# Four unrolled FFN loops become hardware loops, one on each of four instruction streams

## What was changed

The loop over `i` runs four times and covers two FFN steps a turn, steps 1 to 8 on TensorE. Before, Python writes out its body four times on each stream. After, the body stands once on each stream, and the engine runs it four times, with a branch and with `i` in a register. The counts of the waits in the body that hold `i` (`6 * q + 3 * f + c - 2`, `Y_SET + at - 1` and so on), and the addresses of the loaded weight blocks, are then computed from the register; where `q` isn't a Python integer, `rest_waits` adds a semaphore increment behind a weight load's wait. GpSimd has no part in the FFN.

```diff
             gate_up(0, tail_of_c=True)
             pe.wait_ge(S["c_lo3"], 2 * TILES)
-            for i in range((FFQ - 3) // 2):
+            with pe.Fori(0, (FFQ - 3) // 2) as i:
                 for half in range(2):
                     gate_up(2 * i + 1 + half)
                     down(2 * i + half, half)
...
-            for i in range((FFQ - 3) // 2):
+            with act.Fori(0, (FFQ - 3) // 2) as i:
                 step(2 * i + 1, 1)
                 step(2 * i + 2, 0)
             step(FFQ - 2, 1)
...
-            for i in range((FFQ - 3) // 2):
+            with dve.Fori(0, (FFQ - 3) // 2) as i:
                 step(2 * i + 1, 1)
                 step(2 * i + 2, 0)
             step(FFQ - 2, 1)
...
-            for i in range((FFQ - 3) // 2):
+            with sp_.Fori(0, (FFQ - 3) // 2) as i:
                 for half in range(2):
                     q = 2 * i + 1 + half
                     for x in (4, 5):
```

## The program it belongs to

```python
def residual_tail(h, oa, ob, g_out_a, g_out_b, w_out, g_ffn, w_gate, w_up, w_down):
    mixed = jnp.concatenate([rmsnorm(oa, g_out_a), rmsnorm(ob, g_out_b)], axis=-1)
    h = h + mixed @ w_out
    u = rmsnorm(h, g_ffn)
    return h + (jax.nn.silu(u @ w_gate) * (u @ w_up)) @ w_down
```

## The kernel as it stood

| | before |
|---|---|
| time, median of 3 (range) | 1544.4 us (1543.35 to 1544.85) |
| the profiled execution | 1544.85 us, span 1543.1 us, granted TensorE clock 0.954 |
| PE (TensorE) busy | 1432.6 us, 93% of the span, 9041 matmuls |
| PEld (weight loads) busy | 1320.6 us, 86%, 9041 loads |
| DVE (VectorE), ACT (ScalarE), POOL (GpSimd) busy | 37%, 31%, 15% |
| instructions in all | 22490 |

### Profiler output for the unedited kernel

The page is one execution under the profiler, slowest core; times in us unless marked ns, Lnnn a source line. Parts: engine busy times, 40 slices in busy tenths (PEclk is TensorE's granted clock), DMA queues, the critical chain, the costliest instruction groups (busy, mean ns, idle before and its releaser), DMA issues.

```text
span 1543.1 us, 22490 instructions
## 1 busy us (share of the span) xinstructions
PE 1432.6 (93%) x9041; PEld 1320.6 (86%) x9041; DVE 566.4 (37%) x1366; ACT 475.6 (31%) x1044; POOL 229.2 (15%) x325
## 2 busy tenths in 40 slices
PE   5888899787999977899999999999999999999996
PEld 3777788765887755788899999999999999999996
DVE  6224453223122231444423333425243434335155
ACT  6224454145354465333421111121112111121103
POOL 2014444044343365000000000000000000000000
PEclk8899999889997988899999999999999999999998
DMA  7611111212111121310321112021111111120002
GB/s 188 107 31 52 32 40 39 85 36 67 67 39 32 65 90 61 135 42 33 95 82 42 42 42 68 16 69 41 55 42 42 42 42 42 41 69 14 28 1 113
DMA packets 104687, 87.34 MB, mean 57 GB/s; under 512 B 14336, under 2 KB 95328, under 8 KB 104072
## 3 DMA queue, kind: packets, MB, share of 16 engines
q1 hardware_dynamic: 104584, 85.91, 19.1%
HBM read 71.10 MB, written 14.89 MB: 56 GB/s over the span
## 4 chain that ended last, share of the span: by engine, by line
PE 84%; ACT 5%; DVE 3%; POOL 3%; DMA 3%; issue 2%; SPq 0%; ACTq 0%; DVEq 0%; POOLq 0%
PE ps L445 26%; PE ps L446 25%; PE ps L447 25%; PE ps L633 2%; PE ps L748 2%; ACT ph_x L1024 1%; DMA cb<-c_scratch 1%; ACT sp_x L1025 1%; POOL wo_lo L1647 1%; PE ps L645 1%; DMA out<-raw 1%; DMA out<-outb 1%; POOL pl_w L1662 1%; PE ps L604 1%; PE ps L564 1%
## 5 line engine op out<-in xcount | busy, mean ns | idle before, releaser
L1561 DVE TENSOR_TENSOR outs<-outs,ps 128x384 f32<-128x384 f32 (+1 forms) x264 | 134.5, 510 | 108.8 <-PE ps L447 108.8
L1546 DVE TENSOR_TENSOR gu<-ps,sg 128x384 f32<-128x384 f32 (+1 forms) x66 | 34.6, 524 | 237.8 <-PE ps L447 237.8
L1710 POOL TENSOR_TENSOR pl_x<-sp_x,ph_x 128x512 fp32r<-128x512 f32 (+5 forms) x120 | 100.8, 854 | 140.1 <-ACT sp_x L1025 138.9
L1183 ACT ACTIVATE h_hi<-gu 128x384 fp32r<-128x384 f32 (+1 forms) x66 | 32.9, 498 | 222.4 <-DVE gu L1546 222.4
L1024 ACT ACTIVATE ph_x<-ps,negc 128x512 fp32r<-128x512 f32 (+5 forms) x120 | 62.8, 523 | 74.6 <-PE ps L645 74.6
L445 PE MATMUL ps<-f_hi,ff0hi 128*128 128x384 f32 (+1 forms) x264 | 85.7, 325 | 0.0
L445 PE MATMUL ps<-f_hi,ff2hi 128*128 128x384 f32 (+1 forms) x264 | 85.6, 324 | 0.0
L445 PE MATMUL ps<-f_hi,ff1hi 128*128 128x384 f32 (+1 forms) x264 | 85.6, 324 | 0.0
L445 PE MATMUL ps<-f_hi,ff3hi 128*128 128x384 f32 (+1 forms) x264 | 85.6, 324 | 0.0
L446 PE MATMUL ps<-f_lo,ff0hi 128*128 128x384 f32 (+1 forms) x264 | 85.3, 323 | 0.0
L446 PE MATMUL ps<-f_lo,ff1hi 128*128 128x384 f32 (+1 forms) x264 | 85.2, 323 | 0.0
(11 more groups left out here) (287 smaller groups left out, 3849.4 us busy)
## 6 DMA issues: line engine op xcount, KB each, us to landing
raw<-in_w_gate SPq DMA_DIRECT2D x22, 512.0 KB, 5.4
raw<-in_w_up SPq DMA_DIRECT2D x22, 512.0 KB, 4.9
raw<-in_w_down SPq DMA_DIRECT2D x22, 512.0 KB, 4.0
raw<-in_w_in SPq DMA_DIRECT2D x14, 512.0 KB, 3.9
cb<-c_scratch SPq DMA_DIRECT2D x4, 1312.0 KB, 7.2
xt<-in_x_prompt SPq DMA_DIRECT2D x8, 512.0 KB, 4.1
out<-outb SPq DMA_DIRECT2D x16, 256.0 KB, 3.0
raw<-in_w_out SPq DMA_DIRECT2D x8, 512.0 KB, 3.9
```

Of the source, the lines that this page charges most:

```text
L1183: act.activation(h_hi[par][:, f, c0:c0 + n], gu[(f + c) % 2][:, 0:n], ACT.Copy).then_inc(S["g_hi"], 1)
L1546: dve.tensor_tensor(gu[(f + c) % 2][:, 0:n], bank(3 + c, n), sg[c][:, 0:n], ALU.mult)\
L1561: add = dve.tensor_tensor(y, y, bank(6 + o % 2, whole * P).rearrange("p (t m) -> p t m", t=whole), ALU.add)
L1710: pool.tensor_tensor(pl_x[at][0:rows, 0:n], sp_x[at][0:rows, 0:n], ph_x[at][0:rows, 0:n].bitcast(F32), ALU.subtract).then_inc(S["x_pl"], 1)
```

## Timing with the edit

Slower: a run takes 1.1% more time than it did.

| | before | after |
|---|---|---|
| time, median of 5 (range) | 1544.4 us (1542.56 to 1547.21) | 1562.73 us (1560.83 to 1565.28) |
| ratio to before, 95% interval | | 1.0113 [1.0089, 1.0139] |
| span of the profiled execution | 1543.1 us | 1558.6 us |

A forecast was written before the change was run, and what follows sets the result against it. The prediction took TensorE to bound the FFN and summed 1544.4 us + 8 us for three branches + 3 us for register-counted waits to about 1556 us, range 1546 to 1577, with a 0.83 chance of slower.

The forecast's parts named there:

- That TensorE bounds the stage: FFN: TensorE busy 100.00 us in 100 us, VectorE at 37%; whatever the change costs TensorE's stream is added to the end.
- That the start of the body is fetched again at each branch: Branch back, taken three times: 864 matmuls plus weight loads far exceed one 16 KB transfer, so TensorE runs dry; 8 us.
- The price of a branch: TensorE's loop branch: small load of 3.03 us less about 0.4 us of queued matmuls, 3 x 2.6 = 8 us.
- Register arithmetic in the waits: 288-row chunk of `down`: 0.1 us per pair of groups, four pairs a step, eight steps, adds 3 us.
- the wider chunks have slack: Chunks of `down` wider than 288 rows: register arithmetic between a wait and its add was given no cost.
- The way to no slowdown: Loop branch and waits: next body fetched ahead across the branch, register work hidden behind queued matmuls, leaving 1545 us.
- its two terms: TensorE's three branches back, 8 us, and register-counted waits in the 288-row chunk of `down`, 3 us.
- its upper end: Top of the range, 1577 us: allows for 0.5 us a pair of groups, or dearer branches.

## Review

### Why the prediction was right, and which of its steps missed

**The main cause.** Of the 18 us, 14 are lost at the three branches back of TensorE's loop, because the body's instructions have to be transferred again on every turn; the other 4 come from waits of VectorE in `down`. With only TensorE's stream as a loop the kernel took 1560.08 us (ratio 1.0106); with only the other three streams as loops 1546.37 us (ratio 1.0018). That it is the transfers is shown by moving the same loop within the instruction stream, with all else of the stage as it was. With 48 semaphore increments put at the start of TensorE's stream, so that the loop lies 48 instructions further on, the trace has no gap at a branch, 52 transfers on TensorE's instruction queue instead of 79, and a stage only 3.9 us longer than unrolled; the kernel took 1550.56 us (ratio 1.0051, with runs from 1544.55 to 1561.39). With 116 increments the trace has three gaps of 3.0 to 3.1 us again, 79 transfers and 1562.03 us (ratio 1.0112).

**That TensorE bounds the stage** and any gap there goes to the end: right. The differences of TensorE's blocks add up to 18.1 us, and the medians differ by 18.3 us.

**That the start of the body is fetched again at each branch**: the event was right, the reason wrong. The prediction argued that 864 matmuls and as many weight loads are far more than one transfer of 16 KB, so that the start must be gone. But the body can stay: in the run with the loop shifted by 48 instructions TensorE's queue brought nothing for 438 us, across all three branches. What counts is where the body lies in the stream, which the prediction did not consider; so it was partly luck that the loss came at all. The runs fit blocks of 256 instructions and a memory of eight such blocks that asks for the next block ahead of need. The body of 1804 instructions covers eight. Where it runs far enough into the eighth (some 233 instructions after the change, 93 when shifted by 116), the ninth drives out the first and the whole body comes again, nine transfers a turn; where it leaves the eighth after some 25, everything stays. The size of the memory and these offsets are worked out from transfer counts and from where the matmuls stalled; they were not measured by themselves. The Trainium skill, "Runtime: NRT & Kernel Launch", section "Instruction fetch mechanics", gives TensorE 128 KiB of instruction memory, that is 2048 instructions, refilled in blocks of 16 KiB. The runs agree: eight blocks fit the counts, and 79 transfers moved 1.29 MB, 16.3 KB each. The same section of the Trainium skill says that a taken branch waits for a DMA where its target isn't in the current window of two blocks. The gaps show such a wait, but not the limit of two blocks: in the run shifted by 48 the target lay 1804 instructions back, about seven blocks, and no transfer came for it; the measurement decides.

**The price of a branch**, estimated at 2.6 us from a small load of 3.03 us less 0.4 us of queued matmuls, which no row showed: the gap itself added 3.0 to 3.2 us, near enough, 9.3 us in place of 8. What the sum left out stands behind the gap: the next 72 matmuls took 13.27, 12.77 and 13.53 us in place of 11.62, 4.7 us in all. Two things do this. TensorE has been idle for 2.9 to 3.0 us, and behind two of the three gaps the granted clock fell (0.60 in 4 us behind the first, 0.87 and 0.70 in two stretches of 4 us behind the third); at the lower level of 1.2 GHz matmuls start 0.32 us apart instead of 0.175. And the second block of instructions is needed after only 16 matmuls; behind the second branch, where the clock held, TensorE stopped for it once more, 1.12 us between two starts, and behind the third 0.54 us. This was the mis-sized term: gap and slower block together, a branch cost 4.7 us, not 2.6.

**Register arithmetic in the waits**, put at 0.1 us for each pair of groups in the 288-row chunk of `down`, 3 us in all, a figure that no row showed: right for that chunk, which takes 0.36 us longer in each `down`, 2.9 us for eight. The step that missed is that the wider chunks have slack. At the start of each `down` VectorE gets to its first add 0.16 us later, as its work on the hidden values ahead of it starts late, and TensorE's third group waits for that add: 1.3 us more for eight. Each `down` gained 0.5 us, 4.1 us for eight. It is there with the other engines' loops alone (24.21 to 24.32 us a `down`) and absent with TensorE's loop alone (23.70 us). In both places TensorE waits for VectorE's adds; that VectorE's own registers delay them is read from the timelines and not shown by a run with its loop alone. TensorE's own arithmetic costs nothing that shows.

**The way to no slowdown** that the prediction named, that the next body is fetched ahead across the branch, is not what the runs show. With the loop shifted by 48 instructions the branch passes in 0.14 us between matmuls because nothing has to be fetched at all, and the register work still costs its 3.9 us. Whether the body stays depends on the position of the loop in the stream, which no row of the kernel before shows.

Taken together, the forecast of about 12 us more fell short of the 18.3 us measured: 9.3 us of gaps and 2.9 us in the 288-row chunk were close to its two terms, and the 4.7 us behind the branches and the 1.3 us at the start of `down` were missing. The range held because its upper end allowed for dearer branches.

### What to carry to other kernels

A hardware loop on the bounding engine can be free or cost several us a turn with the same body: compare the instruction queue's transfers with the length of the program. Here 79 transfers, where 52 bring the whole program once, meant that the body came again each turn. Before blaming the branch, move the loop by a few dozen instructions; which shift helps has to be tried, as 48 removed the gaps here and 116 did not. A body shorter by a block should help too, but wasn't tried. Register counts in waits matter only where two engines hand buffers back and forth without slack; there about 0.1 us for each pair of hand-overs adds up.

### What the hardware showed unexpectedly

A loop body of 1804 TensorE instructions ran four times from one fetch (52 transfers for the whole program), and a shift of 68 further instructions took that away (79). Forty-eight semaphore increments right ahead of the loop held TensorE up for 5.2 us; the trace has them 0.15 us apart, the first of them still beside the last matmuls. An idle time of about 3 us on TensorE was followed by the lower clock behind four of the six gaps of the kernel after the change and of the run shifted by 116, and not behind the other two.
